# Queries stored in blocks of 32 tokens, one spread of the last roots, and the MLP norm taken out of the up stage

**Profiler page.** One profiled execution on the slowest core, in us unless ns is written; L12 is line 12 of the kernel. 1 busy time (PEld: TensorE's weight loads), 2 busy tenths in 40 slices (PEclk: granted clock), 3 DMA queues, 4 the chain that ended last, 5 costly groups with the idle time before them and its releaser, 6 DMA issues.

```text
span 336.1 us, 6386 instructions; the slowest of 8 cores (335.4 to 336.1 us)
## 1 busy us (share of the span) xinstructions
PE 325.9 (97%) x2611; PEld 320.9 (95%) x2611; DVE 220.8 (66%) x340; ACT 176.2 (52%) x319; POOL 45.4 (14%) x63
## 2 busy tenths in 40 slices
PE   8999999999999999999999999999999999999983
PEld 8899999898999999999999999999999999999983
DVE  1795999988578979758666666777445444444302
ACT  4784835676545657567555555555344344434100
POOL 0000699994200000000000000000000000000001
PEclk9988999999999998899899999999999999999995
DMA  7999766433357667638645555565555655530004
GB/s 173 299 337 311 203 192 209 136 101 103 105 185 200 224 197 213 180 117 238 202 149 177 188 182 185 187 189 189 187 189 180 194 176 179 162 112 2 0 0 129
DMA packets 19229, 57.84 MB, mean 172 GB/s; under 512 B 2944, under 2 KB 4960, under 8 KB 19200
## 3 DMA queue, kind: packets, MB, share of 16 engines
q1 hardware_dynamic: 17568, 56.19, 53.9%
q10 hardware_dynamic: 1632, 1.24, 1.4%
HBM read 56.13 MB, written 1.39 MB: 171 GB/s over the span
## 4 chain that ended last, share of the span: by engine, by line
PE 78%; DVE 8%; issue 6%; ACT 4%; DMA 2%; ACTq 1%; POOLq 0%; SPq 0%
PE prod L360 23%; PE prod L361 23%; PE prod L362 23%; DVE wsplit L743 3%; DMA head_raw<-head 2%; DVE qbuf L784 1%; ACT pr L616 1%; ACT wsplit L556 1%; PE prod L380 1%; PE prod L385 1%; PE prod L388 1%; PE rest L380 1%; PE rest L385 1%; PE rest L388 1%; DVE pr L813 1%
## 5 line engine op out<-in xcount | busy, mean ns | idle before, releaser
L556 ACT ACTIVATE wsplit<-raw 128x1024 fp32r<-128x1024 f32 (+1 forms) x100 | 102.9, 1033 | 90.0 <-PE prod L362 89.1
L743 DVE TENSOR_TENSOR wsplit<-raw,wsplit 128x1024 fp32r<-128x1024 f32 (+1 forms) x100 | 121.0, 1211 | 29.8 <-PE prod L362 29.8
L360 PE MATMUL prod<-nH,wsplit 128*128 128x260 f32 (+1 forms) x408 | 118.1, 290 | 0.0
L361 PE MATMUL prod<-nL,wsplit 128*128 128x260 f32 (+1 forms) x408 | 116.5, 286 | 0.0
L362 PE MATMUL prod<-nH,wsplit 128*128 128x260 f32 (+1 forms) x408 | 115.9, 284 | 0.0
L360 PEld LDWEIGHTS prod<-nH,wsplit 128*128 128x128 f32 x408 | 77.8, 191 | 0.7
L362 PEld LDWEIGHTS prod<-nH,wsplit 128*128 128x128 f32 x408 | 78.0, 191 | 0.0
L361 PEld LDWEIGHTS prod<-nL,wsplit 128*128 128x128 f32 x408 | 77.9, 191 | 0.0
L360 PE MATMUL prod<-hidH,wsplit 128*128 128x260 f32 x256 | 72.4, 283 | 0.0
L362 PE MATMUL prod<-hidH,wsplit 128*128 128x260 f32 x256 | 72.4, 283 | 0.0
L361 PE MATMUL prod<-hidL,wsplit 128*128 128x260 f32 x256 | 72.1, 282 | 0.0
(11 more groups left out here) (146 smaller groups left out, 413.5 us busy)
## 6 DMA issues: line engine op xcount, KB each, us to landing
raw<-weights SPq DMA_DIRECT2D x92, 512.0 KB, 3.8
head_raw<-head SPq DMA_DIRECT2D x7, 384.0 KB, 12.3
raw<-weights SPq DMA_DIRECT2D x8, 320.0 KB, 2.8
xT<-x ACTq DMA_DIRECT2D x4, 176.0 KB, 8.8
xT<-x SPq DMA_DIRECT2D x4, 176.0 KB, 12.5
y<-hT SPq DMA_DIRECT2D x2, 260.0 KB, 3.2
head_raw<-head SPq DMA_DIRECT2D x2, 192.0 KB, 4.4
rope<-tables SPq DMA_DIRECT2D x1, 352.0 KB, 15.2
```

The source lines that it names most:

```text
L360: nc.tensor.matmul(out, wh, high, start=first, stop=False)
L361: nc.tensor.matmul(out, wh, low, start=False, stop=False)
L556: return nc.scalar.activation(out, in_, ACT.Copy, scale=scale)
L743: return tt(out, x, f(high), ALU.subtract)
```

**Timings so far.**

| what | value |
|---|---|
| time, median of three | 339.33 us |
| the profiled execution's own time; span of its slowest core | 337.8 us; 336.1 us |
| TensorE busy | 325.9 us, 97% of the span |
| VectorE, ScalarE, GpSimd busy | 220.8, 176.2, 45.4 us |
| VectorE busy between 50 and 80 us | 27.8 of 30 us |
| TensorE busy between 58 and 60 us, and between 76 and 78 us | 1.35 of 2 and 1.45 of 2 us |
| matmuls that start from 144 to 146 us, and in the 2 us after | 17, then 19 |
| granted TensorE clock, 126 to 140 and 156 to 170 us | 0.81 (1.00 in most other stretches) |
| granted TensorE clock, 320 to 330, then 330 to 337 us | 0.87, then 0.50 |
| VectorE scaling of y: two tiles at once, one tile, the last tile with its gain | 692, 418, 479 ns |

**Task.**

```python
n = _rmsnorm(x, norm_mix);  z = n @ w_in                 # q, k, v, pool input, two gates
merged = sigmoid(gp) * pool_out + sigmoid(ga) * (attn @ w_attn_up)
h = x + merged @ w_out                                    # D_MODEL = 1024
h = h + square(relu(_rmsnorm(h, norm_mlp) @ w_up)) @ w_down   # D_FF = 4096
y = _rmsnorm(h, norm_final)                               # x * rsqrt(mean(x^2) + 1e-6) * g
...
# attention: 8 query heads, 2 KV heads, head_dim 64, rotary, sinks, blocks of 64 frames
```

**Modification.**

- q is written as blocks of 32 tokens by 4 heads, so that each head's 32 tokens are neighbours; before, the 4 heads of a token were neighbours. The attention result is read and split in the same order. The first transposes of the probabilities and the first values come one unit later, and `row_max` comes before `attn_low`.
- The MLP norm is not applied to `up`. relu and square run on the raw product, and the down product is multiplied by 1/(mean square + eps) before it is added to h. The root of that norm is no longer taken.
- The low parts of merged and of the squared tiles, and the sums of squares of h, move from VectorE to GpSimd. Each up unit has one square on ScalarE, and VectorE copies its high part. The factor 0.5 of merged moves to the addition of `out`.
- At the end the roots are spread once; VectorE scales all tiles, in five parts; twelve extra matmuls run while TensorE would wait.

```diff
-PROBS_AT = [14, 16, 18, 19, 20]
-VALUES_AT = [15, 17, 19, 20, 21]
+PROBS_AT = [15, 16, 18, 19, 20]
+VALUES_AT = [16, 17, 19, 20, 21]
...
-SCALED = [(0, 2, "vector"), (2, 4, "vector"), (5, 7, "gpsimd"), (4, 5, "vector"), (7, 8, "vector")]
+SCALED = [(0, 1), (1, 3), (3, 5), (5, 7), (7, 8)]
+KEEP_AWAKE = [8, 4]
+BLOCK = P // NJ
...
-        qbuf = own("qbuf", [P, N, NJ])
+        qbuf = own("qbuf", [P, NJ * N])
+        q_blocks = qbuf[:, 0:NJ * MAIN].rearrange("p (b j n) -> p b j n", j=NJ, n=BLOCK)
...
+            def keep_awake(gap):
+                u = len(UNITS) - 1
+                for _ in range(KEEP_AWAKE[gap]):
+                    nc.tensor.matmul(prod[0][:, 0:N], split_of(u, 0)[:, 0:P], hidH[:, 0, :], start=True, stop=True)
...
+            keep_awake(0)
             for i in range(len(GROUPS_AT)):
                 if i < len(HALVES):
                     pe.wait_ge(*s_sq.at("last", i))
...
+            keep_awake(1)
             pe.wait_ge(*s_ftinv.at())
-            for wide in (rms_wide, rms_wide_again):
-                for i, at in enumerate(GROUPS_AT):
+            for i, at in enumerate(GROUPS_AT):
...
-                if (kind, m) == ("up", 0):
-                    root("h")
                 if kind == "up":
                     act.wait_ge(*s_relu.at(m))
-                    nc.scalar.activation(hidH[:, m, :], relu[:, m % 2, :], ACT.Square).then_inc(s_fH.sem, 1)
                     nc.scalar.activation(relu[:, m % 2, :], relu[:, m % 2, :], ACT.Square).then_inc(s_fS.sem, 1)
...
-                tt(kT[:, :] if i == NJ else qbuf[:, :, i], q, pair, ALU.add).then_inc(s_rot.sem, 1)
+                by_block = lambda t: t[:, 0:MAIN].rearrange("p (b n) -> p b n", n=BLOCK)
+                tt(q_blocks[:, :, i, :], by_block(q), by_block(pair), ALU.add).then_inc(s_rot.sem, 1)
+                if i == NJ - 1:
+                    tt(q_sample, qk_raw[:, 0:NJ, MAIN:N], partner[:, 0:NJ, MAIN:N], ALU.add)
...
+            def invert_mean_square_h():
+                dve.wait_ge(*s_sum.at("h"))
+                link(nc.vector.tensor_scalar(inv_h[:, :], squares_sum[:, 0:N], 1.0 / D, EPS, op0=ALU.mult, op1=ALU.add))
+                nc.vector.reciprocal(inv_h[:, :], inv_h[:, :]).then_inc(s_inv_h.sem, 1)
...
-                    stt(out=relu[:, m % 2, :], in0=bank(kind, m), scalar=0.0, in1=rms_h[:, :], op0=ALU.max,
-                        op1=ALU.mult).then_inc(s_relu.sem, 1)
+                    if m >= 2:
+                        dve.wait_ge(*s_fL.at(m - 2))
+                    nc.vector.tensor_scalar(relu[:, m % 2, :], bank(kind, m), 0.0, None, ALU.max).then_inc(s_relu.sem, 1)
...
                     for cols in parts:
-                        tt(hT[:, m, cols], hT[:, m, cols], bank(kind, m)[:, cols], ALU.add).then_inc(s_down.sem, 1)
+                        link(tt(relu[:, m % 2, cols], bank(kind, m)[:, cols], inv_h[:, cols], ALU.mult))
+                        tt(hT[:, m, cols], hT[:, m, cols], relu[:, m % 2, cols], ALU.add).then_inc(s_down.sem, 1)
...
-                    low(hidL[:, m, :], relu[:, m % 2, :], hidH[:, m, :]).then_inc(s_fL.sem, 1)
+                    nc.vector.tensor_copy(hidH[:, m, :], relu[:, m % 2, :]).then_inc(s_fH.sem, 1)
...
-            pool.wait_ge(*s_wide_copied.at())
-            for i, (lo, hi, eng) in enumerate(SCALED):
...
+            for m in range(KD):
+                merged_low(m)
+            for k in range(1, KD):
+                add_square_h(k)
+            for m in range(KF):
+                hidden_low(m)
```

More of the change, by code:

```diff
@@ L105 @@
 OUT_GROUP, OUT_TAIL = 3, 2
+INVERT_H_AT = 3
 HALVES = [(0, P), (P, N)]
 GROUPS_AT = [0, P, N - P]
-SCALED = [(0, 2, "vector"), (2, 4, "vector"), (5, 7, "gpsimd"), (4, 5, "vector"), (7, 8, "vector")]
+SCALED = [(0, 1), (1, 3), (3, 5), (5, 7), (7, 8)]
+KEEP_AWAKE = [8, 4]
 WARM_UP = 14
+BLOCK = P // NJ
 PARTNERS = [(p + ROT // 2) % ROT if p < ROT else p for p in range(32)]
@@ L151, in build @@
         acc = own("acc", [P, XC])
-        rms_x, rms_h, rms_f = own("rms_x", [P, XC]), own("rms_h", [P, N]), own("rms_f", [P, N])
+        rms_x, inv_h = own("rms_x", [P, XC]), own("inv_h", [P, N])
         rms_t = own("rms_t", [P, len(GROUPS_AT)])
@@ L197, in build @@
         assert max(top[0], end_hidden) <= 229344, (top[0], end_hidden)
+        q_blocks = qbuf[:, 0:NJ * MAIN].rearrange("p (b j n) -> p b j n", j=NJ, n=BLOCK)
+        q_sample = qbuf[:, NJ * MAIN:].rearrange("p (j n) -> p j n", j=NJ)
         ident = cst[:, 0:P]
@@ L236, in pool_up, with mixed_rows, heads_apart @@
             return (mixed, turned)[m % 2][:, 0:N]
+        def mixed_rows(c):
+            if c == CHUNKS:
+                return mixed[:, 0:NJ * OWN].rearrange("p (j n) -> p j n", j=NJ)
+            return mixed[:, 0:NJ * CH].rearrange("p (r j n) -> p r j n", r=2, j=NJ)
+        def heads_apart(tile, c):
+            if c == CHUNKS:
+                return tile[:, :, MAIN:N]
+            return tile[:, :, c * CH:(c + 1) * CH].rearrange("p j (r n) -> p r j n", r=2)
         def half_columns(half):
@@ L244, in build @@
         token_sums = rest[:, 0:len(GROUPS_AT), 0:1].rearrange("p g o -> p (g o)")
-        rms_wide, rms_wide_again = mixed[:, 0:N], score[:, 0, 0:N]
+        rms_wide = mixed[:, 0:N]
         def group_columns(i):
@@ L268, in build @@
         s_rope = Signal("rope_scaled", [()])
-        s_sum, s_root, s_r = Signal("squares_summed", norms), Signal("root_taken", norms), Signal("root_inverted", norms)
+        s_sum, s_root, s_r = Signal("squares_summed", norms), Signal("root_taken", norms[:1]), Signal("root_inverted", norms[:1])
+        s_inv_h = Signal("mean_square_inverted", [()])
         s_nH, s_nL = (Signal(f"gained_{n}", [(kind, k) for kind in "xh" for k in range(KD)]) for n in ("high", "low"))
@@ L292, in build @@
         s_ft, s_ftroot, s_ftinv = (Signal(f"token_{n}", [()]) for n in ("squares_summed", "roots_taken", "roots_inverted"))
-        s_wide, s_wide_copied = Signal("roots_widened", [(0,), (1,)]), Signal("wide_roots_copied", [()])
-        s_y = {eng: Signal(f"y_normed_{eng}", [(i,) for i, scaled in enumerate(SCALED) if scaled[-1] == eng]) for eng in ("vector", "gpsimd")}
+        s_wide, s_y = Signal("roots_widened", [()]), Signal("y_normed", [(i,) for i in range(len(SCALED))])
         def bank_read(p):
@@ L347, in _ @@
                     sp.dma_start(v_old_out, vold).then_inc(copy_out, 16)
-            for i, (lo, hi, eng) in enumerate(SCALED):
-                if eng == "vector":
-                    sp.wait_ge(*s_y[eng].at(i))
+            for i, (lo, hi) in enumerate(SCALED):
+                if i % 2 == 0:
+                    sp.wait_ge(*s_y.at(i))
                     sp.dma_start(y[:, lo:hi, :], hT[:, lo:hi, :]).then_inc(y_out, 16)
@@ L445, in transpose_v @@
                 nc.tensor.transpose(mixed[0:DEC, 0:P], v_normed[:, OWN_AT:XC], ident).then_inc(s_vt.sem, 1)
-            def tokens_of(rows, lo, hi):
-                return qbuf[rows, lo:hi, :].rearrange("p n j -> p (n j)")
             def scores(c):
@@ L461, in scores @@
                     if c == CHUNKS:
-                        q = tokens_of(rows, MAIN, N)
+                        q = qbuf[rows, NJ * MAIN:]
                         nc.tensor.matmul(score[0:ROWS_S, g, 0:DEC], q, kT[rows, OWN_AT:XC], start=True, stop=True)
@@ L466, in scores @@
                     for pair in range(2):
-                        at = c * CH + pair * (P // NJ)
-                        q = tokens_of(rows, at, at + P // NJ)
+                        at = (2 * c + pair) * P
+                        q = qbuf[rows, at:at + P]
                         ins = nc.tensor.matmul(score[:, g, pair * P:(pair + 1) * P], q,
@@ L542, in _ @@
             ins.then_inc(s_ft.sem, 1)
+            keep_awake(1)
             pe.wait_ge(*s_ftinv.at())
-            for wide in (rms_wide, rms_wide_again):
-                for i, at in enumerate(GROUPS_AT):
[L548 to L551, removed]
+            for i, at in enumerate(GROUPS_AT):
+                first = at if i < 2 else HALVES[1][0] + P
+                ins = nc.tensor.matmul(rms_wide[:, first:at + P], rms_t[:, i:i + 1].to_broadcast([P, P]),
+                                       ident[:, first - at:P], start=True, stop=True)
+            ins.then_inc(s_wide.sem, 1)
         @block.scalar
@@ L576, in square, with root_x @@
                 nc.scalar.activation(sq[:, k, :], hT[:, k, :], ACT.Square).then_inc(s_sq.sem, 1)
[L578 to L581, removed]
+            def root_x():
+                act.wait_ge(*s_sum.at("x"))
+                nc.scalar.activation(rms_x[:, :], squares_sum[:, 0:XC], ACT.Sqrt, bias=eps, scale=1.0 / D).then_inc(s_root.sem, 1)
             def gain_y(m):
@@ L626, in attn_high @@
                 act.wait_ge(*s_pv.at(c))
-                w = OWN if c == CHUNKS else CH
-                copy(attH[:, :, c * CH:c * CH + w].rearrange("p j n -> p n j"),
```

(93 more changed lines are left out.)

2 lines of the change are left out of this document (removed).

**Effect.** The edit cost 0.59% of the run time.

The changed kernel took 340.81 us, the median of seven runs, beside 338.92 us for the kernel before. The ratio is 1.0059, with a 95% interval from 1.0042 to 1.0076: about 2.0 us slower. The profiled execution took 340.68 us, and its slowest core, core 1, spans 338.7 us.

A forecast was written before the change was run, and what follows sets the result against it. TensorE, busy for 97% of the span, was taken as the bound. Attention -1.3, start of up -0.2 and end +0.25 gave about -1.2 us: 338.1 us, range 336.1 to 340.1.

The forecast's parts named there:

- the end of the kernel: After the last product: multiplication, table load, faster spread and smaller last store together come to +0.25 us.
- TensorE bounds the kernel: Through out, up and down TensorE hardly waits, so most VectorE and ScalarE work leaving those stages buys nothing.
- The second square: ScalarE or VectorE work leaving the stages where TensorE hardly waits; removing it was expected to buy nothing.
- Attention gains 1.3 us: TensorE's waits in attention go: 0.7 us for first normed probabilities, 0.6 us for exponentials before the sample scores.
- The rotation write: In attention, each of four writes costs 1221 ns with heads interleaved; in blocks, about a third was expected.
- The start of up gains 0.2 us without the root: At the start of up the root and its reciprocal go; two matmuls fewer there save about 0.2 us.
- The multiplication after down costs 0.7 us: At the end, the down product needs multiplying before its addition: two more halves with two hand-offs, +0.7 us.
- The table load falls into the end and costs 0.55 us: ScalarE's 1.28 us square-root table load falls before the last root, where ScalarE waited only 0.72 us: +0.55 us.
- At full clock the spread takes 0.7 us less: At the end, the first spread of the roots takes about 0.7 us less of its 1.36 us at full clock.
- VectorE's five scalings: At the end they add up to 2.98 us; GpSimd's ended 3.03 us after the first spread: no gain.
- The last store is half as large: At the very end, the halved last store of y saves about 0.3 us.
- The strongest way to slower: Attention stalls only move on, extra matmuls fail to keep the clock up, end costs 1 us net: 340.3 us.

**Why the prediction was wrong.**

A gain of 1.2 us was forecast, and the kernel became 2.0 us slower. The main cause is the end of the kernel, which the forecast had held to be worth only 0.25 us: there two things were lost, time on the chain from the last product to the spread of the roots, and time in the stores of y. On a chip where the changed kernel was 3.1 us slower, putting the MLP norm back into up, which makes that chain 1.18 us shorter, took away 1.6 us (ratio 1.0092 to 1.0045). The new end (one spread, all scaling on VectorE, y stored in five new parts, twelve extra matmuls) put alone into the kernel before cost 1.3 us (1.0038, and 1.0039 on another chip with all stores from one queue). On that other chip the cost went to nothing when y was cut into its old five parts again (0.9997). Together that is 2.9 of the 3.1 us. On the chip of the first result, too, the chain was 1.18 us longer on every core.

- *TensorE bounds the kernel, and work moved between VectorE, ScalarE and GpSimd in out and up buys nothing.* Right for what was tested. With the low parts and the sums of squares back on VectorE the ratio was 1.0088, with them on GpSimd 1.0092. The second square was not put back alone.
- *Attention gains 1.3 us, as two stalls of 0.7 and 0.6 us go.* The two stalls went, but the size was wrong: a stall of 1.0 us appeared at later scores, and attention as a whole gained 0.4 us (39.7 to 39.3 us from the first scores to the first product of the attention up-projection, at full clock). The rotation write fell from 1221 to 1017 ns, not to a third. To call the waits seen before a gain was to forget that the chain beside TensorE may end last again a unit later.
- *The start of up gains 0.2 us without the root.* It gained nothing: up took 92.71 us in the kernel before with the new end, norm at relu, and 92.71 us in the changed kernel with its tiles at their old addresses, norm after down.
- *The multiplication after down costs 0.7 us.* Right in kind: the chain was 3.27 us with it and 2.70 us without it, 0.57 us.
- *The table load falls into the end and costs 0.55 us.* Right: the chain was 3.88 us, and 3.27 us with the table loaded early, 0.6 us in the time too.
- *At full clock the spread takes 0.7 us less.* Too large. On seven of the eight cores the spread took 0.83 us, about 0.5 us less than the 1.36 us of one spread at half clock. But only four cores had spread at half clock before; on the other four the two spreads took 1.50 us together, 0.75 us each, and there was nothing to gain. On the slowest core of the profiled execution the new spread took 1.41 us: the granted clock had fallen to its lower level, 1.2 GHz, about when the spread began, 0.6 us after the last extra matmul.
- *VectorE's five scalings add up to 2.98 us and end where GpSimd's did: no gain.* Right: by the rows they add up to 2.97 us, and they took 2.64 us. The last scaling ended 3.44 us after the start of the spread with the old end and 3.51 us with the new, in the mean of the cores.
- *The last store is half as large, so the end is 0.3 us shorter.* This step failed most. It looked at the last store alone. The new cuts made all stores together longer: on two other chips than the first, by 1.3 us in the time, and from 3.7 us to about 5 us from the first byte of y to the last. With the old cuts and everything else of the new end the ratio was 0.9997.
- *The strongest way to slower: the stalls move to the next wait and the clock is not kept up, 340.3 us.* Both happened in part, and the time came out at 340.81 us. That the figure lies so close is luck, as its terms leave out the cuts.

What stays open. How the 2.0 us on the first chip divide was not separated. In the profiled executions there the spans of the eight cores grew by 1.5 us in the mean: the last product came 0.55 us later, the chain to the spread was 1.18 us longer on every core, and spread to end of span went from 8.3 to 8.1 us. The quicker spread and the earlier first store outweigh the stores there, which took 4.3 instead of 3.8 us. From the slowest core before to the slowest core after, the last product came 1.6 us later: out took 0.7 us longer and up 1.4 us, with slower matmuls (2.91 instead of 2.88 us for a unit of up) and a third stretch at a granted clock of 0.81. No run on that chip tests these two. Nor do the 1.6 and 1.3 us rule out a part for the slower matmuls, which made up 0.86 us longer: the noise of the differences is about 0.5 us.

Nor was it separated what in the cuts is slow. Each partition's row of y is 8,320 bytes; the new parts begin at bytes 0, 1040, 3120, 5200 and 7280, the old ones at 0, 2080, 4160, 5200 and 7280, and the new ones also send a part half as large first. The traces narrow it. With the new end alone a packet of 2,080 bytes took 86 ns, in the mean of the cores, in the part at byte 1040; with the old cuts put back it took 89 ns in each of the first two parts. The part at byte 5200 holds the same bytes with either cut, and its packets took 188 ns in the first of these runs, 126 ns in the second. In the first trace of the changed kernel the part at byte 3120 took 85 to 89 ns a packet on cores 0, 2, 4 and 6 and 146 to 217 ns on cores 1, 3, 5 and 7. So the byte at which a part begins does not by itself make it slow. Whether cores that store at the same time slow each other was not tested.

**What to carry to other kernels.**

At the end of a kernel, add up the whole chain from the last product to the last byte landed, and price the cuts of the final stores by a run of their own: here the transfer engines stayed mostly 80 to 90% busy while their rate halved. Taking out a function may move its table load to a place where it is waited for, 0.6 us here; an unused call of the function early puts it back off the chain. A stall seen in a trace is the most that a change can gain there, not what it will gain.

**What the runs showed that was not expected.**

The addresses of the tiles changed the pace of the matmuls. Without a tile of 1,040 bytes ahead of the weight buffers, a unit of 24 matmuls in up took 2.91 us, 121 ns each; with an unused tile of that size there it took 2.88 us, 120 ns each, and up took 92.71 instead of 93.57 us on all eight cores. The two runs were on different chips, but on the first of these, too, up took 92.71 us in the kernels with a tile there. It isn't the addresses alone: in the first profile of the changed kernel one core, core 4, kept 2.88 us without the tile. Why the placement matters stays open. Those 0.86 us did not show in the time of the run with the unused tile (ratio 1.0087, 1.0052 to 1.0121, against 1.0092 without it), but the interval is wide enough to hide them. Its spread to end of span was 9.1 us in the mean, 9.0 us without the tile.

How the stores of y were cut changed how long they took: on two chips 3.7 us from the first byte to the last, in the mean of the cores with one set of cuts, 4.9 to 5.3 us with the other. On one core the same 1.07 MB, with the engines about as busy, moved at 330 to 410 GB/s with the one and, after the first 2 us, mostly at 120 to 220 GB/s with the other.
